# Key transposes moved from the attention projection to the first up projection of a two-layer decoder step

## The chip, the core and the metric

One Trainium2 chip, one of its cores. The core has five engines with a queue each: PE (TensorE: matmuls and transposes), DVE (VectorE), ACT (ScalarE), POOL (GpSimd) and SP (SyncE, which here only issues DMAs). The metric is the device time of one execution in microseconds (us). The kernel before takes 597.8 us, the median of three runs (597.74 to 598.03).

## The reference, cut to what matters

One inference step of a two-layer trunk, for a prompt of 256 tokens and for 8 samples of one token each, with the same weights. Layer 0 is sparse softmax attention (8 heads of 128), layer 1 a recurrent block; each is followed by a gated MLP of width 2816. The part that matters here:

```python
q, k, v, qi, ki, wi = attn_project(ap, pos_p, w_attn_in[j])      # prompt
o = dsa_prompt(q, k, v, qi, ki, wi)                              # softmax over 64 keys a query
hp = hp + o.reshape(bsz, s, QKV_W) @ w_attn_out[j]
kp.append(k); vp.append(v); kip.append(ki)                       # k and v are outputs too
q, k, v, qi, ki, wi = attn_project(asm, pos_s, w_attn_in[j])     # samples, cached keys
o = dsa_sample(q, k, v, qi, ki, wi, cache_k, cache_v, cache_kidx, j, page_table)
...
o, fb = conv_ffn(rmsnorm(hp, norm_ffn[i]), ..., *ffn)            # up projection, gate, down
```

The outputs `new_k_prompt` and `new_v_prompt` are token-major (a row is a token); the kernel computes both feature-major (a partition is a feature), so they have to be turned.

## The kernel before

All 264 tokens (256 of the prompt, 8 of the samples) stand beside each other in the free dimension, `T = 264`. Every projection is cut into units of 128 output features. A unit (`unit`, line 1501) is 24 f16 matmuls of 128x128 weights and 264 columns: 8 chunks of the contraction, each with high x high, high x low and low x high part. For each unit SP loads 512 KB of f32 weights into `stage` (line 451), ACT makes the high half (`hi`, line 592) and DVE the low half (`lo`, line 980). There are four stage slots, four weight slots and four PSUM banks `acc` that units take in turn, so unit u waits for the eviction of unit u - 4 (`bank_free`) and for its own low half. The PSUM banks A, B, C, E (`misc`) serve everything else.

Units 0 to 26 are the attention's input projection in the order of `ORDER` (lines 48, 49): k0 to k7 are units 17 to 24, v6 and v7 are 25 and 26. Units 27 to 34 are the output projection (`U_OUT` = 27), units 35 to 78 the first up projection (`U_UP[0]` = 35; gate and value units alternate). Each engine's order is written out by hand, as a loop over steps u, with work of the heads put between the units. The parts around the change:

- PE, step u: `unit(u)`, then `heads_of_step(u)`: turns of keys or values (`turn_token_major`, lines 1594 and 1595: two f32 transposes into bank B), `head_logits(u - 21)` (lines 1603, 1604), `turn_p(u - 23)` (lines 1610 to 1612, waits for POOL's normalised weights `p_norm`), `head_out(u - 25)` (lines 1620, 1621). The table `TURN_K` puts key h behind unit 19 + h; each turn waits for the rotated key (`roped`, from POOL, line 1990) and for ACT's copy of the turn before (`kv_kept`).
- Samples: DVE's `sample_dots` (line 1110), then at its step 21 the maxima and differences of the samples' logits (lines 1252 to 1254, `smx_done`); ACT takes the exponential (line 794), and PE turns the weights inside unit 23 (`turn_weights`, lines 1689 to 1693, at slot i = 8 of 16 between the matmuls). DVE spreads them (lines 1137, 1139, `pb_done`), and PE multiplies them with the gathered values inside units 24 and 25: `sample_values` (line 1641), one a slot, 16 in each unit, an f32 matmul of 128x128 weights and 8 columns that runs as two passes.
- ACT, step u: `after_heads(u)` holds `keep_turned` (line 688), the copy of a turned key or value out of PSUM; then `swap_halves(u)` (lines 700, 701), `exp_scores` (line 665), `hi` of a later unit.
- DVE, step u: `rope(u)` (lines 1060, 1061), `logits(u - 21)` (line 1093, `lg_max`), `sums` (line 1098), `lo` of a later unit. `head_logits(h)` on PE waits for `lg_max` of head h - 1.
- POOL, step u: the subtraction that ends the rotation (line 1990), gathers of the cache, the scaling of the softmax weights (line 2003, `p_norm`).
- First up projection: ACT's loop over j has the convolution's first tap (line 871), `hi`, the gelu (line 877), the high part of the product (line 862), `hi`. SP stores the turned keys and values (`store_kv`) behind the load of unit 38.

## Time and profile before

| | |
|---|---|
| median of three runs | 597.8 us (597.74 to 598.03) |
| profiled execution: device time | 598.23 us |
| profiled execution: span of the core | 596.4 us |
| around the span | 1.83 us |
| granted PE clock over the span | 0.997 |
| PE busy | 580.9 us (97%) |
| DVE busy | 460.9 us (77%) |
| ACT busy | 368.3 us (62%) |
| POOL busy | 217.1 us (36%) |
| DMA moved | 113.29 MB, mean 190 GB/s |

Busy time of an engine is the share of the span in which it had an instruction in flight. A PE matmul of 264 columns is listed with 276 ns, but the next one starts 0.112 us later: matmuls overlap, so costs on PE are read from the distance of two starts and not from the listed duration. In a timeline row the columns are start, duration, engine, line, operation, output<-inputs, shapes, count, and in brackets the idle time before it with what ended that. Times are counted from the start of the span.

### The profile page before, as it was taken

How to read it: one execution, taken by the hardware profiler on the slowest of the kernel's cores; microseconds unless marked ns; L12 is line 12 of the kernel's file. 1: busy time of each engine (PE TensorE's matmuls, PEld its weight loads, DVE VectorE, ACT ScalarE, POOL GpSimd, SP SyncE). 2: the span in 40 equal slices, each digit the busy share in tenths (PEclk: the TensorE clock that was granted, in tenths of full speed). 3: DMA queues.
4: the chain of work that ended last, by engine and by line, in shares of the span. 5: the costliest groups of instructions: out<-in, count | busy, mean ns of one | idle time of the engine just before them, and what ended most of it. 6: DMA issues, size and time to landing. Idle time of an engine off the chain costs nothing.

```text
span 596.4 us, 12726 instructions
## 1 busy us (share of the span) xinstructions
PE 580.9 (97%) x5015; PEld 502.7 (84%) x5015; DVE 460.9 (77%) x927; ACT 368.3 (62%) x625; POOL 217.1 (36%) x213
## 2 busy tenths in 40 slices
PE   7999998999999999999999999999999999999995
PEld 7888787988888888888888888787888888888885
DVE  4799899556887887788678897899887778785542
ACT  6974566576675656565555788655765666564322
POOL 4242328723254545451010112223544544432220
PEclk9999999999999999999999999999999999999998
DMA  9949668319776767688997862064766667778602
GB/s 266 262 130 264 197 179 267 108 56 300 235 201 193 203 188 203 190 233 235 262 272 212 237 172 72 1 177 140 211 197 195 197 192 201 230 214 240 183 9 74
DMA packets 205421, 113.29 MB, mean 190 GB/s; under 512 B 5561, under 2 KB 202217, under 8 KB 205337
## 3 DMA queue, kind: packets, MB, share of 16 engines
q1 hardware_dynamic: 203169, 106.33, 63.4%
q0 software_dynamic: 1680, 5.79, 2.9%
q8 instruction: 40, 0.66, 0.5%
q10 hardware_dynamic: 512, 0.35, 0.2%
q14 instruction: 20, 0.16, 0.1%
HBM read 108.83 MB, written 3.86 MB: 189 GB/s over the span
## 4 chain that ended last, share of the span: by engine, by line
PE 78%; DVE 15%; ACT 3%; issue 2%; POOL 1%; ACTq 0%; DVEq 0%; POOLq 0%
PE acc L1522 23%; PE acc L1519 23%; PE acc L1516 23%; DVE w_lo L980 5%; DVE area L1110 1%; ACT w_hi L592 1%; PE misc L1874 1%; PE acc L1703 1%; DVE scratch L1060 1%; PE acc L1705 1%; PE acc L1704 1%; PE acc L1542 1%; DVE area L1061 1%; PE misc L1641 1%; DVE aL L989 1%
## 5 line engine op out<-in xcount | busy, mean ns | idle before, releaser
L1516 PE MATMUL acc<-aH,w_hi 128*128 128x264 f16 (+1 forms) x888 | 245.1, 276 | 1.9 <-DVE aL L989 1.4
L1519 PE MATMUL acc<-aL,w_hi 128*128 128x264 f16 (+1 forms) x888 | 245.1, 276 | 0.0
L1522 PE MATMUL acc<-aH,w_lo 128*128 128x264 f16 (+1 forms) x888 | 245.0, 276 | 0.0
L980 DVE SCALAR_TENSOR_TENSOR w_lo<-stage,w_hi 128x1024 f16<-128x1024 f32 (+1 forms) x155 | 204.6, 1326 | 28.2 <-ACT w_hi L592 28.2
L592 ACT ACTIVATE w_hi<-stage 128x1024 f16<-128x1024 f32 (+1 forms) x155 | 171.2, 1110 | 32.7 <-PE acc L1522 25.2
L1516 PE MATMUL acc<-zH,w_hi 128*128 128x264 f16 x384 | 106.0, 276 | 0.0
L1519 PE MATMUL acc<-zL,w_hi 128*128 128x264 f16 x384 | 106.0, 276 | 0.0
L1522 PE MATMUL acc<-zH,w_lo 128*128 128x264 f16 x384 | 106.0, 276 | 0.0
L1516 PEld LDWEIGHTS acc<-aH,w_hi 128*128 128x128 f16 (+1 forms) x888 | 87.0, 98 | 15.9 <-DVE aL L989 1.9
L1519 PEld LDWEIGHTS acc<-aL,w_hi 128*128 128x128 f16 (+1 forms) x888 | 88.3, 99 | 13.5
L1522 PEld LDWEIGHTS acc<-aH,w_lo 128*128 128x128 f16 (+1 forms) x888 | 88.3, 99 | 12.6
L1979 POOL TENSOR_TENSOR scratch<-work,r0z 128x264 f32<-128x264 f32 x44 | 65.4, 1487 | 75.2 <-ACT work L877 75.2
L1977 POOL COPY ftail<-scratch 128x10 f32<-128x10 f32 x44 | 49.1, 1117 | 35.3 <-DVE scratch L1321 35.0
L871 ACT ACTIVATE work<-scratch,fprm 128x264 f32<-128x264 f32 x44 | 26.7, 607 | 48.6 <-DVE scratch L1321 48.4
L1321 DVE TENSOR_TENSOR scratch<-acc,rinv 128x264 f32<-128x264 f32 x44 | 19.0, 431 | 39.3 <-PE acc L1522 39.2
L1522 PEld LDWEIGHTS acc<-zH,w_lo 128*128 128x128 f16 x384 | 37.6, 98 | 5.6
L1516 PEld LDWEIGHTS acc<-zH,w_hi 128*128 128x128 f16 x384 | 37.6, 98 | 5.6
L1519 PEld LDWEIGHTS acc<-zL,w_hi 128*128 128x128 f16 x384 | 37.6, 98 | 5.6
L877 ACT ACTIVATE work<-work 128x264 f32<-128x264 f32 x44 | 18.6, 423 | 34.7 <-DVE work L1334 34.7
L1914 POOL TENSOR_TENSOR sqsum<-sqsum,sq 128x264 f32<-128x264 f32 x18 | 16.3, 905 | 58.9 <-ACT sq L612 58.7
L1990 POOL TENSOR_TENSOR area<-area,scratch 128x264 f32<-128x264 f32 x16 | 20.5, 1283 | 42.2 <-DVE area L1061 42.0
L604 ACT ACTIVATE aH<-hT,gcol 128x264 f16<-128x264 f32 x24 | 12.3, 514 | 33.1 <-DVE hT L1354 17.8
(416 smaller groups left out, 944.2 us busy)
## 6 DMA issues: line engine op xcount, KB each, us to landing
stage<-in_w_ffn_up SPq DMA_DIRECT2D x88, 512.0 KB, 4.7
stage<-in_w_ffn_down SPq DMA_DIRECT2D x32, 704.0 KB, 5.8
stage<-in_w_attn_in SPq DMA_DIRECT2D x22, 512.0 KB, 6.2
stage<-in_w_rec_in SPq DMA_DIRECT2D x16, 512.0 KB, 4.9
stage<-in_w_attn_out SPq DMA_DIRECT2D x8, 512.0 KB, 3.8
stage<-in_w_rec_out SPq DMA_DIRECT2D x8, 512.0 KB, 3.8
area<-in_w_attn_in SPq DMA_DIRECT2D x4, 512.0 KB, 4.8
area<-in_x_prompt SPq DMA_DIRECT2D x2, 512.0 KB, 5.1
```

Of the source, the lines that this page charges most:

```text
L592: nc.scalar.activation(halves_of(u)[0], stage[:, s, 0:n, 0:cols], ACT.Copy, scale=WSCALE).then_inc(hi_done, 1)
L871: nc.scalar.activation(c32[:, p, :], gs[:, p, :], ACT.Identity, scale=fprm[layer][:, FROW_W + 2, j:j + 1], bias=fprm[layer][:, FROW_B, j:j ...
L877: nc.scalar.activation(c32[:, p, :], c32[:, p, :], ACT.Gelu_apprx_tanh).then_inc(gelu_done, 1)
L980: v.scalar_tensor_tensor(low, stage[:, place_in_line(u) % 4, 0:n, 0:cols], WSCALE, high, ALU.mult, ALU.subtract).then_inc(lo_done, 1)
L1321: v.tensor_tensor(gs[:, p, :], acc[:, u % 4, 0:T], rinv[:], ALU.mult).then_inc(acc_read, 1)
L1516: t_.matmul(out, high[:, c, :], xH[:, x0 + c, :], start=first and c == 0, stop=False)
L1519: t_.matmul(out, high[:, c, :], xL[:, x0 + c, :], start=False, stop=False)
L1522: ins = t_.matmul(out, low[:, c, :], xH[:, x0 + c, :], start=False, stop=last and c == n - 1)
L1914: g.tensor_tensor(sqsum[:], sqsum[:], sq[:, c % 2, :], ALU.add).then_inc(ss_done, 1)
L1977: g.tensor_copy(ftail[:, :, j], gs[:, p, TP - 2:T]).then_inc(tail_copied, 1)
L1979: g.tensor_tensor(gr[:, p, :], c32[:, p, :], r0z[:], ALU.mult).then_inc(gr_done, 1)
L1990: g.tensor_tensor(dst, dst, rot[0:part, (before(u) + 1) % 2, :], ALU.subtract).then_inc(roped, 1)
```

## The change

- The eight turns of keys leave `TURNS`; `turn_token_major` and `keep_turned` are left with the eight values.
- PE turns key h inside unit 37 + 2h (the gate units of j = 1 to 8 of the first up projection) at slot i = 8, by `turn_key`: the same two f32 transposes, into bank A or B in turn, with a wait for the copy of key h - 2.
- ACT copies key h by `keep_key(h)` in its loop of the first up projection at j = h + 1, between the product's high part and the second `hi`.
- SP stores keys and values behind the load of unit 61 instead of unit 38.
- `turn_weights` moves inside unit 23 from slot 8 to slot 12.
- The samples' values of unit 24 go two to a slot in slots 8 to 15 instead of one to a slot in slots 0 to 15. Unit 25 keeps one a slot.

```diff
--- before.py
+++ after.py
@@ -73,9 +73,8 @@
 LAST_STEP = LG + 5 + 7
 INSIDE = 26
 VALUES_AT = 18
-TURN_K = (19, 20, 21, 22, 23, 24, 25, 26)
 TURN_V = (11, 12, 14, 15, 16, 17, 27, 28)
-TURNS = sorted([(TURN_V[h], "v", h) for h in range(H)] + [(TURN_K[h], "k", h) for h in range(H)])
+TURNS = [(TURN_V[h], "v", h) for h in range(H)]
 
 
 ROW_CONV_STATE = 0
@@ -521,7 +520,7 @@
                 for u in range(U_UP[layer], U_DOWN[layer]):
                     j, half = divmod(u - U_UP[layer], 2)
                     load(u, w_up[layer], j * P + half * DFF)
-                    if u == U_UP[0] + 3:
+                    if u == U_UP[0] + 26:
                         store_kv()
                 for u in range(U_DOWN[layer], U_DOWN[layer] + 2 * DC):
                     j, half = divmod(u - U_DOWN[layer], 2)
@@ -681,11 +680,14 @@
                 act.wait_ge(kv_turned, n + 1)
                 if at >= LG + 4:
                     act.wait_ge(o_mm, at - LG - 3)
-                if kind == "k" and h == 4:
-                    act.wait_ge(qb_read, 4)
-                tok = ktok if kind == "k" else vtok
-                bank = E if n == len(TURNS) - 1 else B
-                nc.scalar.copy(tok[:, :, h * P:(h + 1) * P], bank[:, TP:2 * TP].rearrange("p (t d) -> p t d", t=2)).then_inc(kv_kept, 1)
+                bank = E if n == H - 1 else B
+                nc.scalar.copy(vtok[:, :, h * P:(h + 1) * P], bank[:, TP:2 * TP].rearrange("p (t d) -> p t d", t=2)).then_inc(kv_kept, 1)
+
+            def keep_key(h):
+
+                act.wait_ge(kv_turned, H + h + 1)
+                bank = (A, B)[h % 2]
+                nc.scalar.copy(ktok[:, :, h * P:(h + 1) * P], bank[:, 0:TP].rearrange("p (t d) -> p t d", t=2)).then_inc(kv_kept, 1)
 
             def swap_halves(u):
 
@@ -877,6 +879,8 @@
                     nc.scalar.activation(c32[:, p, :], c32[:, p, :], ACT.Gelu_apprx_tanh).then_inc(gelu_done, 1)
                     if j:
                         split_z(j - 1)
+                    if layer == 0 and 1 <= j <= H:
+                        keep_key(j - 1)
                     if 0 < j < FC - 1:
                         hi(u + 5)
                 split_z(FC - 1)
@@ -1576,23 +1580,30 @@
             def turn_token_major(n):
 
                 at, kind, h = TURNS[n]
-                last = n == len(TURNS) - 1
+                last = n == H - 1
                 if last:
                     pe.wait_ge(so_done, 1)
                 elif at > LG + 4:
                     pe.wait_ge(o_lo, lows(at - LG - 5))
-                if kind == "k":
-                    pe.wait_ge(roped, before(U_K[h]) + 1)
-                else:
-                    pe.wait_ge(v_read, h + 1)
+                pe.wait_ge(v_read, h + 1)
                 if n:
                     pe.wait_ge(kv_kept, n)
                 if n == 0:
                     pe.wait_ge(sscore_kept, 1)
-                src = kT[:, h, :] if kind == "k" else vT[:, h % 2, :]
+                src = vT[:, h % 2, :]
                 bank = E if last else B
                 t_.transpose(bank[:, TP:TP + P], src[:, 0:P], ident)
                 t_.transpose(bank[:, TP + P:2 * TP], src[:, P:TP], ident).then_inc(kv_turned, 1)
+
+            def turn_key(h):
+
+                if h >= 2:
+                    pe.wait_ge(kv_kept, H + h - 1)
+                bank = (A, B)[h % 2]
+                t_.transpose(bank[:, 0:P], kT[:, h, 0:P], ident)
+                t_.transpose(bank[:, P:TP], kT[:, h, P:TP], ident).then_inc(kv_turned, 1)
+
+            KEYS_AT = [U_UP[0] + 2 * h + 2 for h in range(H)]
 
             def head_logits(h):
                 pe.wait_ge(roped, before(U_K[h]) + 1)
@@ -1639,6 +1650,11 @@
                 if h == 0:
                     pe.wait_ge(vg_in[j], 16)
                 t_.matmul(E[:, 64 + 8 * h:72 + 8 * h], vgat[:, j, h * P:(h + 1) * P], pb[:, j, h, :], start=j == 0, stop=j == 3)
+
+            def values_two_a_slot(i):
+
+                for n in (2 * i, 2 * i + 1):
+                    sample_values(n // 4, n % 4)
 
             def spread_queries():
 
@@ -1729,8 +1745,10 @@
                 if u == 3:
                     pe.wait_ge(x_kept, 2)
                 if u < U_OUT:
-                    if u in (24, 25):
-                        between = lambda i: sample_values(4 * (u - 24) + i // 4, i % 4)
+                    if u == 24:
+                        between = lambda i: values_two_a_slot(i - 8) if i >= 8 else None
+                    elif u == 25:
+                        between = lambda i: sample_values(4 + i // 4, i % 4)
                     elif u == 5:
                         between = lambda i: index_products() if i == 6 else None
                     elif u == 6:
@@ -1740,7 +1758,7 @@
                     elif u == 15:
                         between = lambda i: spread_queries() if i == 4 else None
                     elif u == 23:
-                        between = lambda i: turn_weights() if i == 8 else None
+                        between = lambda i: turn_weights() if i == 12 else None
                     elif u == INSIDE:
                         between = lambda i: heads_of_step(INSIDE) if i == 7 else None
                     else:
@@ -1831,6 +1849,8 @@
                 for u in range(u0, u0 + 2 * FC):
                     if u == u0 + 1:
                         unit_low_last(u)
+                    elif layer == 0 and u in KEYS_AT:
+                        unit(u, aH, aL, between=lambda i: turn_key(KEYS_AT.index(u)) if i == 8 else None)
                     else:
                         unit(u, aH, aL, ready=a_ready(k) if u == u0 else None)
                     if u == u0 + 1:
@@ -1851,7 +1871,7 @@
                 unit(u, zH, zL)
                 if u == U_OUT + SLOTS:
                     pe.wait_ge(st_kept, 2)
-                    pe.wait_ge(kv_kept, len(TURNS))
+                    pe.wait_ge(kv_kept, H)
                     for i in (1, 2):
                         t_.transpose(E[0:H * NS, i * P:(i + 1) * P], st[:, i, :], ident).then_inc(st_turned, 1)
             pe.wait_ge(smp_kept, 2)
```

## Rows read from the trace of the kernel before

**Rows 1.** The page: busy time of each engine, and the chain's shares by engine.
```profile
PE 580.9 (97%) x5015; PEld 502.7 (84%) x5015; DVE 460.9 (77%) x927; ACT 368.3 (62%) x625; POOL 217.1 (36%) x213
PE 78%; DVE 15%; ACT 3%; issue 2%; POOL 1%; ACTq 0%; DVEq 0%; POOLq 0%
```

**Rows 2.** Busy time by stretch: PE, PEld, DVE, ACT, POOL, granted clock, DMA share, GB/s.
```profile
86.00:98.00 12.00, 10.45 (x86) 8.32 (x83) 11.93 (x34) 6.16 (x11) 9.35 (x8) 1.00 0.77 222
...
210.00:240.00 30.00, 30.00 (x269) 26.10 (x267) 24.48 (x47) 18.49 (x30) 14.62 (x12) 1.00 0.68 196
```

**Rows 3.** The chain that ended last, 85 to 170 us: start, us, what.
```profile
94.52 0.34 DVE work L1093
...
97.50 0.61 DVE zL L1254
...
121.27 0.39 ACT scratch L712
```

**Rows 4.** Waits, 85 to 130 us: line, releaser, us in total, times, longest.
```profile
PE misc L1594 <- POOL area L1990: 1.5, 2, 1.2
...
PEld misc L1641 <- DVE mb L1139: 0.3, 1, 0.3
```

**Rows 5.** PE's timeline: a turn of a key without a wait, and step 23.
```profile
83.66 0.27 PE L1594 MATMUL misc<-ca,area 128*128 128x128 f32 x1
...
83.88 0.28 PE L1516 MATMUL acc<-aH,w_hi 128*128 128x264 f16 x1
...
98.16 0.43 PE L1689 MATMUL misc<-md,ones 8*128 8x64 f32 x2 [0.23 <-DVE zL L1254]
...
99.16 0.29 PE L1519 MATMUL acc<-aL,w_hi 128*128 128x264 f16 x1
...
100.99 0.30 PE L1594 MATMUL misc<-ca,area 128*128 128x128 f32 x1 [0.41 <-ACT area L688]
...
101.23 0.39 PE L1603 MATMUL misc<-area 128*128 128x128 f32 x2
...
102.22 0.28 PE L1516 MATMUL acc<-aH,w_hi 128*128 128x264 f16 x1
```

**Rows 6.** POOL's timeline: the softmax weights of head 0.
```profile
99.95 0.99 POOL L2003 TENSOR_SCALAR work<-work,prcp,r0tok 128x128 f32<-128x128 f32 x2 [0.34 <-DVE prcp L1098]
```

**Rows 7.** PE's timeline: one sample value between two matmuls of a unit.
```profile
103.25 0.28 PE L1641 MATMUL misc<-pb,area 128*128 128x8 f32 x2
103.39 0.27 PE L1519 MATMUL acc<-aL,w_hi 128*128 128x264 f16 x1
```

**Rows 8.** PE's timeline: f32 matmuls of 128x128 weights and one column, back to back.
```profile
588.80 0.50 PE L1824 MATMUL misc<-ones,sqsum 128*128 128x1 f32 x4
589.24 0.20 PE L1824 MATMUL acc<-ones,sqsum 128*8 128x1 f32 x2
```

**Rows 9.** DVE's timeline: the output of head 1 is split.
```profile
120.78 0.42 DVE L1102 TENSOR_TENSOR zL<-misc,zH 128x256 f16<-128x256 f32 x1
```

**Rows 10.** PE's timeline: steps 27 and 28, and the start of unit 40.
```profile
121.25 0.33 PE L1594 MATMUL misc<-ca,scratch 128*128 128x128 f32 x1
...
125.22 0.46 PE L1603 MATMUL misc<-area 128*128 128x128 f32 x2 [0.30 <-DVE nmx L1093]
...
165.69 0.28 PE L1522 MATMUL acc<-aH,w_lo 128*128 128x264 f16 x1
165.88 0.27 PE L1516 MATMUL acc<-aH,w_hi 128*128 128x264 f16 x1
```

**Rows 11.** ACT's timeline: the copy of a turned key, and the gelu of the up projection.
```profile
100.50 0.34 ACT L688 COPY area<-misc 128x256 f32<-128x256 f32 x1
...
222.93 0.42 ACT L877 ACTIVATE work<-work 128x264 f32<-128x264 f32 x1 [0.83 <-DVE work L1334]
```

**Rows 12.** DMA issues, 132 to 152 us and 205 to 240 us: count, KB, us to landing.
```profile
out_new_k_prompt<-area SPq DMA_DIRECT2D x2, 512.0 KB, 8.2
...
stage<-in_w_ffn_up SPq DMA_DIRECT2D x13, 512.0 KB, 4.6
```

## The prediction

> **What bounds the kernel now.** I read the page first: PE is busy for 97% of the span and carries 78% of the chain that ended last, DVE 15% [rows 1]. So I asked for busy time by stretch. In the first up projection PE has no idle time at all, 269 matmuls in 30 us or 0.112 us from start to start; in attention from 86 to 98 us it is DVE that is full (11.93 of 12 us) while PE leaves 1.5 us idle [rows 2]. The change takes work out of the stretch that DVE bounds and puts it where PE bounds. The chain shows the same: from 85 to 98.1 us every piece but one belongs to DVE (rotations, weight splits, the samples' dot products), up to L1254, which ends at 97.50 + 0.61 = 98.11; PE starts turn_weights at 98.16 [rows 3, 5]. Third, the waits: PE waits 1.5 us in two key turns for POOL's rotated key, 0.41 us in a third for ACT's copy, 0.3 us before the first sample value [rows 4, 5].
>
> **Price of a turn.** Where nothing is waited for, PE starts the first transpose at 83.66 and goes on with a matmul at 83.88: 0.22 us [rows 5]. Eight turns are 1.8 us, wherever they stand.
>
> **Up to turn_weights.** Without the turns of k0, k1 and k2 PE reaches step 22 about 2.5 us earlier (1.5 us of waits and three turns or more, 0.22 each, with a late start at each wait). That is not kept. head_logits(1) stands next and waits for DVE's maxima of head 0, whose last piece ends at 94.52 + 0.34 = 94.86 [rows 3]. DVE did not wait for PE on its way there, so this time stays. PE goes on at 95.0, has head_logits behind it 0.7 us later, starts unit 23 at 95.7 and has its 19 matmuls ahead of slot 12 issued at 95.7 + 19 x 0.112 = 97.8. L1254 still ends at 98.11, so turn_weights starts at 98.16, as before; DVE's chain absorbs everything until then. The exponential on ACT hangs on the same L1254, so the interrupted unit resumes at 99.16, as before [rows 5]. What is gained is the order: 5 matmuls are left behind slot 12, not 11. The unit ends at 99.16 + 5 x 0.112 = 99.72, not 100.39: 0.67 us earlier. Had only the keys moved, this gain would have been zero.
>
> **Step 23.** Before, the turn of k4 waits for ACT and the step runs from 100.39 to 102.22. From L1603 at 101.23 to unit 24 at 102.22 are 0.99 us, of which turn_p is 3 x 0.11, head_logits 0.66 [rows 5]. After, head_logits ends at 100.4, and turn_p(0) becomes the next late thing: it needs POOL's L2003, which ends at 99.95 + 0.99 = 100.94 [rows 6]. Its chain (maxima on DVE, exponential on ACT behind that of the samples, reciprocal on DVE) has no link to PE's earlier arrival. So turn_p starts at 101.0, unit 24 at 101.4: **0.83 us** gained in all.
>
> **Unit 24 and the values.** Slots 8 to 15 start 1.5 us into the unit, at 102.9, behind pb_done (102.5): the wait of 0.3 us goes [rows 4]. The price of two values in a slot is not in the trace. One value puts 0.14 us between two matmuls (103.25 to 103.39) [rows 7]. Back to back, f32 passes with 128 fresh weight columns and one column of data start 0.11 us apart (four in 0.44 us) [rows 8]: the load of the weights sets that pace, and a matmul of 264 columns hides one load only. A pair is four passes: three more at about 0.107 and the 0.03 that one value leaves of its 0.14 after its own second pass, 0.35 us against 2 x 0.14 = 0.28. So eight pairs cost **0.6 us** more than sixteen single values. The bounds: 0 if the price per value stays 0.14; 1.3 us if all four passes take 0.11 (0.44 a pair). I take the middle, as the row with adjacent passes is the nearest. The gain is now 0.83 + 0.3 - 0.6 = 0.53 us.
>
> The Trainium skill has a rule here that speaks against the pairing: in "TensorE: Matmul & The Clock Gate", sections "LDWEIGHTS" and "Weight-path perf modes", a weight load costs its columns over 1.2 GHz, and the fast load is off for FP32. For 128 columns that is an estimate of 0.107 us a pass, which the row of adjacent passes bears out at 0.11; by the rule alone a pair would be 0.32 + 0.03 = 0.35 us, the value of the sum.
>
> **Steps 24 to 28.** The turns of k5 and k6 go without anything behind them becoming late (POOL has the weights of heads 1 and 2 ready 1 to 2 us ahead of turn_p): 2 x 0.22 = 0.44 us, gain 0.97. The turn of k7 inside unit 26 is different. At step 27 PE already waits until 121.25 for DVE's L1102, which ends at 120.78 + 0.42 [rows 9, 10], and that chain starts in step 25 and does not get shorter. But the unit's end also releases ACT's copy of v7 (121.27, in the chain), from there the samples' output, a split and the maxima for which PE waits 0.30 us at 125.22 [rows 3, 10]; that wait shrinks by what the other grows. So k7 gives its 0.22 back two steps later: attention gains **1.2 us** (0.2 less if it doesn't).
>
> **The first up projection.** Eight turns inside units without a gap: **+1.8 us**. The only gap there, 0.19 us between starts where 0.11 is normal, at unit 40 (waiting for DVE's product of j = 0), is covered by the turns in units 37 and 39: -0.08 [rows 10]. ACT's eight copies of 0.34 us cost nothing: it idles 0.83 us before each gelu and more before each first tap [rows 11]; in the first iteration `hi` of unit 42 and its low half slip by 0.4 us, and the unit starts over 1 us later. If that cover were gone, each iteration could cost up to 0.34 us. The waits for kv_turned and kv_kept are met two units earlier. On SP the store's wait for sixteen copies stands behind the load of unit 61, which itself waits for a split of j = 9, after the last copy at j = 8: no wait. Its four stores of 512 KB stand ahead of the load of unit 62. A load is issued about 8.5 us ahead of its `hi` and lands in 4.6; a store in the busiest stretch took 8.2 us to land [rows 12]. So it comes just in time and the PE is covered by four split units more: 0, with 1 us as the upper bound. The freed place behind unit 38 hides nothing that PE waits for: 0.
>
> **The sum.** -1.2 + 1.8 - 0.1 = **+0.5 us**. The profiled execution would go from 598.2 (span 596.4) to 598.7; it lies 0.4 us above the median of the runs, and the median would go from 597.8 to **598.3 us**. PE has the same turns as before; the idle time that the turns filled in attention stays idle, since DVE sets the end there, while 0.6 us of weight loads are new.
>
> **Rivals.** (a) *DVE's chain is not stiff.* The long pieces on DVE beside POOL's could fall otherwise, and PE's idle time goes entirely: 1.5 + 0.41 + 0.23 + 0.3 + 0.3 = 2.7 us of waits, less 0.6 for the pairs and with 0.1 of the gap: -2.2 us, 595.6. Against it: the chain from 85 to 98.1 us never passes through PE. A weak form, half of it, is -1.1: 596.7. (b) *The pairs are free.* 0.14 a value as before: +0.5 - 0.6, or 597.7; for it speaks that one value's second pass is already listed 0.03 us behind the first, against it the row of adjacent passes. (c) *Slower: the stores collide with the weight loads of units 62 to 65.* 2 MB at the 0.68 share of DMA in use there. The place is the `hi` of unit 62 on ACT; it decides once the load lands over 8.5 us after its issue. If four loads are each some 3 us late, ACT's gelu and DVE's products fall behind and PE waits on the banks: 2 us, 600.3. Against it: before, the same stores with two more loads of 512 KB beside them held up ACT but not PE. With pairs at 0.44 and k7's turn not given back it is slower too: +0.5 + 0.7 + 0.2, 599.2.
>
> **How the numbers follow.** A measurement of this kernel can tell about 0.2%, 1.2 us, from no change; so same is 596.6 to 599.0. My forecast with its middle price 0.47; (b) 0.18, also inside same; (a) full or half 0.17, nearly all of it faster; (c) with the other slow case 0.18. Faster 0.16, same 0.66, slower 0.18. The range takes in the weak form of (a) and the upper pair price with k7's turn: 596.6 to 599.4; outside it are full (a) and (c).
>
> **What the profile after would show.** L1254 still ending near 98.1 and PE waiting some 2 us at head_logits(1) for nmx; turn_weights at 98.2; turn_p(0) released by L2003; about 0.35 us from the start of a pair to the next matmul; unit 40 about 0.7 us later than before, later units 0.2 us more for each turn, in all 0.5 us late at the end of the up projection and from there on unchanged. An L1254 that ends earlier, a pair at 0.28 us or a gap on PE behind unit 61 would prove steps wrong.

## The result, and the profile after

| | before | after |
|---|---|---|
| median of 16 runs each, us | 597.96 (597.49 to 598.38) | 598.79 (598.2 to 600.45) |
| profiled execution: device time, us | 598.23 | 598.98 |
| profiled execution: span, us | 596.4 | 597.1 |
| granted PE clock over the span | 0.997 | 0.996 |

The ratio after/before is 1.0015, with a 95% interval of [1.0009, 1.0022]: 0.8 us slower by the medians, clear of the noise but well under 2%. The page after, busy time of each engine and the chain's shares:

```profile
PE 581.1 (97%) x5015; PEld 503.3 (84%) x5015; DVE 460.0 (77%) x927; ACT 368.5 (62%) x625; POOL 215.0 (36%) x213
...
PE 77%; DVE 16%; ACT 3%; issue 2%; POOL 1%; ACTq 0%; DVEq 0%; POOLq 0%
```

As in [rows 1], with the same 5015 instructions on PE. Busy time by stretch, the two stretches of [rows 2]:

```profile
86.00:98.00 12.00, 9.88 (x83) 8.03 (x80) 11.93 (x35) 5.74 (x10) 9.14 (x8) 1.00 0.82 240
210.00:240.00 30.00, 29.95 (x267) 25.83 (x266) 24.49 (x47) 18.15 (x28) 13.60 (x11) 1.00 0.88 265
```

DVE is as full as before (11.93 of 12 us), PE has 0.6 us less to do beside it, and the up projection has a first gap. The timeline of DVE after, the last pieces ahead of `head_logits(1)` and of `turn_weights`:

```profile
94.55 0.08 DVE L1097 DVE_READ_ACCUMULATOR2_ANT nmx<- 128x1 f32 x1
...
97.19 0.67 DVE L1258 TENSOR_TENSOR zL<-misc,smx 8x512 f32<-8x512 f32 x1
```

The timeline of PE after, the same places up to the start of unit 24:

```profile
94.77 0.46 PE L1614 MATMUL misc<-area 128*128 128x128 f32 x2 [2.00 <-DVE nmx L1097]
...
97.92 0.43 PE L1705 MATMUL misc<-md,ones 8*128 8x64 f32 x2
...
100.77 0.33 PE L1621 MATMUL misc<-ca,work 128*128 128x128 f32 x1 [0.45 <-POOL work L2023]
...
101.15 0.28 PE L1520 MATMUL acc<-aH,w_hi 128*128 128x264 f16 x1
```

DVE's pieces end 0.23 to 0.25 us earlier than in [rows 3], no more than this execution's earlier start: its first f16 matmul begins at 13.34 us, that of before at 13.60, as the first loads landed otherwise. The time that PE saves waits 2.00 us for DVE at the logits of head 1, and `turn_weights` starts at 97.92 against 98.16 [rows 5], again the start's 0.26. After that `turn_p` waits for POOL, whose product stands here against [rows 6], in POOL's timeline after:

```profile
99.71 1.00 POOL L2023 TENSOR_SCALAR work<-work,prcp,r0tok 128x128 f32<-128x128 f32 x2 [0.34 <-DVE prcp L1102]
```

Unit 24 starts at 101.15 against 102.22 [rows 5]: 1.07, less 0.26, is 0.81 us gained. Unit 24 itself, its first two pairs and its last:

```profile
102.50 0.28 PE L1520 MATMUL acc<-aH,w_hi 128*128 128x264 f16 x1
102.61 0.51 PE L1652 MATMUL misc<-pb,area 128*128 128x8 f32 x4
102.98 0.27 PE L1523 MATMUL acc<-aL,w_hi 128*128 128x264 f16 x1
103.09 0.68 PE L1652 MATMUL misc<-pb,area 128*128 128x8 f32 x4
103.62 0.27 PE L1526 MATMUL acc<-aH,w_lo 128*128 128x264 f16 x1
...
106.44 0.51 PE L1652 MATMUL misc<-pb,area 128*128 128x8 f32 x4
106.80 0.27 PE L1526 MATMUL acc<-aH,w_lo 128*128 128x264 f16 x1
```

A pair takes 0.36 us to the next matmul (106.44 to 106.80, 102.61 to 102.98 with rounding); the second takes 0.53. It holds the first value that needs the last gather, which POOL issues at 95.49. The median of such gathers here is 7.8 us from issue to landing, so about 103.3 is an estimate for this one. In the up projection, a key turned inside unit 37, and the matmul of unit 40 at which PE had stood still before [rows 10]:

```profile
157.88 0.28 PE L1520 MATMUL acc<-aH,w_hi 128*128 128x264 f16 x1
157.99 0.27 PE L1603 MATMUL misc<-ca,area 128*128 128x128 f32 x1
158.10 0.27 PE L1604 MATMUL misc<-ca,area 128*128 128x128 f32 x1
158.21 0.28 PE L1523 MATMUL acc<-aL,w_hi 128*128 128x264 f16 x1
...
165.06 0.28 PE L1520 MATMUL acc<-aH,w_hi 128*128 128x264 f16 x1
...
225.66 0.28 PE L1526 MATMUL acc<-aH,w_lo 128*128 128x264 f16 x1
225.99 0.27 PE L1520 MATMUL acc<-aH,w_hi 128*128 128x264 f16 x1
```

A turn costs 0.22 us (157.99 to 158.21). The last two rows are new: 0.33 us from start to start where 0.11 is normal. ACT's timeline shows what is behind that:

```profile
221.93 1.06 ACT L591 ACTIVATE w_hi<-stage 128x1024 f16<-128x1024 f32 x1 [3.13 <-DMA stage<-in_w_ffn_up]
```

SP's queue:

```profile
209.11 0.58 SPq L469 DMA_DIRECT2D out_new_k_prompt<-area  x1
...
214.23 1.27 SPq L469 DMA_DIRECT2D out_new_v_sample<-smp  x1
215.54 1.45 SPq L450 DMA_DIRECT2D stage<-in_w_ffn_up  x2
```

The six stores hold SP from 209.11 to 215.5, the load of unit 62 is issued behind them, and ACT waits 3.13 us for it. ACT's late high half holds up DVE's low half, and with it DVE's product at L1310, which ends at 225.84 and empties the bank that unit 62 needs. PE's row in the trace of pairs_unit25, where the same gap is longer, names it:

```profile
228.09 0.27 PE L1520 MATMUL acc<-aH,w_hi 128*128 128x264 f16 x1 [0.23 <-DVE work L1310]
```

**One measure for all kernels.** Every one of these kernels has the same f16 matmuls in the same order (4467 rows of them are listed in each trace), so the nth one can be compared between two traces. The table gives its start less that of before, counted from each execution's own first f16 matmul (which lies between 12.83 and 13.60 us). Negative is earlier. This leaves out what the start itself gains or loses: after ends 0.98 later by this measure, but its span is only 0.7 longer, since it started 0.26 earlier. The columns: start of unit 24; of unit 25, behind the work of step 24; a matmul at 127 us, behind the last turn of attention; the first of unit 40 that waited before; the one behind the last key's turn (197 us); the one behind the new gap (226 us); far on in layer 1.

```
kernel           unit 24  unit 25  127 us  unit 40  197 us  226 us  layer 1
after             -0.81    -0.47   -0.91    -0.56   +0.76   +0.98    +0.98
keys_only         -0.83    +0.11   -0.33    +0.02   +1.34   +1.66    +1.65
samples_only      +0.09    +0.48   +0.47    +0.45   +0.45   +0.46    +0.45
weights_slot8     -0.80    -0.39   -0.82    -0.47   +0.85   +0.86    +0.87
no_turns_att      -0.82    -0.09   -0.53    -0.54   -0.54   -0.53    -0.38
no_turns_up       -0.81    -0.36   -0.80    -0.81   -0.81   -0.81    -0.66
stores_spread     -0.83    -0.67   -1.11    -0.75   +0.56   +0.57    +0.58
pairs_unit25      -0.87    +0.94   +1.53    +1.88   +3.20   +3.59    +3.59
short_dve         -2.40    -1.82   -2.26    -1.90   -0.59   -0.59    -0.59
four_early        -0.81    -0.48   -0.92    -0.56   -0.12   -0.11    -0.12
combined          -0.86    -0.54   -0.98    -0.62   -0.18   -0.18    -0.19
```

The row of after is the whole result: attention gains 0.91, the turns take 1.76 back with 0.09 of them covered by the old gap, the new gap takes 0.22. Nothing happens in the other 370 us.

The eight turns are not alike. Behind unit 24 the row of after gains 0.22 three times, once for each turn of k5, k6 and k7 (one of them is lost at step 27 and comes back at step 28): these three cost their full 0.22 before the change too, and moving them changes nothing. The five of k0 to k4 stood in the stretch that other engines bound. They cost five times 0.22, 1.10 us, in the up projection, and attention gives 0.25 back for them, pairs included. With -0.09 and +0.22 for the two gaps that is the 0.98.

Two smaller things vary from one execution to the next and have to be kept apart from the edits. The second pair of unit 24 waits 0.17 us for the last gather in after, nothing in stores_spread, 0.28 in no_turns_up and 0.34 in pairs_unit25, though the code up to there is the same. And the gap behind the stores is 0.32 in keys_only, while a second execution of the same kernel has none. The loss of 0.15 between the last two columns of no_turns_att and no_turns_up falls at one matmul, 332 us in; its cause stays open.

### The profile page after: what moved, and what is told of

It is laid out like the page before. It is cut to its first block, busy times and chain, and to the rows that moved or that the text cites. A ratio compares the mean times of both kernels' runs of the same rounds, so it can differ in the third digit from the quotient of the medians.

```text
span 597.1 us, 12715 instructions
## 1 busy us (share of the span) xinstructions
PE 581.1 (97%) x5015; PEld 503.3 (84%) x5015; DVE 460.0 (77%) x927; ACT 368.5 (62%) x625; POOL 215.0 (36%) x213
## 4 chain that ended last, share of the span: by engine, by line
PE 77%; DVE 16%; ACT 3%; issue 2%; POOL 1%; ACTq 0%; DVEq 0%; POOLq 0%
PE acc L1520 22%; PE acc L1526 22%; PE acc L1523 22%; DVE w_lo L984 5%; DVE area L1114 1%; PE misc L1894 1%; PE acc L1719 1%; DVE scratch L1064 1%; PE acc L1721 1%; PE acc L1720 1%; PE acc L1546 1%; ACT w_hi L591 1%; DVE area L1065 1%; PE misc L1652 1%; DVE aL L993 1%
## 5 line engine op out<-in xcount | busy, mean ns | idle before, releaser
L1997 POOL COPY ftail<-scratch 128x10 f32<-128x10 f32 x44 | 47.3, 1075 | 34.9 <-DVE scratch L1325 34.6
```

The source lines that it names most:

```text
L1997: g.tensor_copy(ftail[:, :, j], gs[:, p, TP - 2:T]).then_inc(tail_copied, 1)
```

## The experiments

The theory: up to unit 24 other engines' chains, DVE's above all, set when PE can go on, so what PE saves there is mostly idle time, while every turn costs its 0.22 us in the up projection. The rivals: the stretch of attention gives all of PE's waits back and something else eats the gain; the turns in the up projection are not what costs; the pairs or the stores decide.

Below, "median" is that of up to 12 runs with the highest and lowest behind it, and the ratio is to the kernel before on the same chip (medians there 597.76 to 597.94).

**no_turns_up.** No key is turned at all, in the layout of after.

```diff
-                    elif layer == 0 and u in KEYS_AT:
-                        unit(u, aH, aL, between=lambda i: turn_key(KEYS_AT.index(u)) if i == 8 else None)
...
-                        keep_key(j - 1)
```

> The changed kernel without the eight turns of keys in the first up projection and without their copies (new_k_prompt is not computed; everything else is). Theory (a turn costs its full 0.22 us where PE has no gap, and nothing else of the move costs more than the stores' 0.2 us): 8 x 0.22 = 1.8 us less than the changed kernel, less the 0.09 us of the gap at unit 40 that comes back, so about 0.9 us below the kernel before (ratio 0.9985). Rival (the turns are cheap there and the paired values are what costs): the time of the changed kernel less 0.5 us at most, 0.3 us above the kernel before or more.

Measured: 597.26 us (596.67 to 598.54), ratio 0.9991 [0.9982, 1.0000]. In the table it follows after to 127 us, 0.11 behind it by a longer wait for the gather, and then stays at -0.81 up to 226 us. There it is 1.79 ahead of after: eight turns of 0.22 are 1.76, the gap behind the stores, which it does not have, is 0.22, the old gap at unit 40, which stays here, takes 0.09 off, and the gather 0.11. The turns cost in full, as eight steps of 0.22 in after's own trace show as well; and even with none of the eight turns anywhere the kernel is only 0.7 us faster than before by the medians, 0.8 by the trace at 226 us. So before the change a turn cost on average at most 0.1 us where it stood, less than half of its 0.22. (This kernel leaves out the turned keys, so it doesn't compute `new_k_prompt`.)

**no_turns_att.** The same from the other side: the kernel before, without its eight key turns (the same output is left out).

```diff
-TURNS = sorted([(TURN_V[h], "v", h) for h in range(H)] + [(TURN_K[h], "k", h) for h in range(H)])
+TURNS = [(TURN_V[h], "v", h) for h in range(H)]
```

> The kernel before without the eight turns of keys and their copies, values and softmax weights where they were (new_k_prompt is not computed). Theory (DVE's chain up to L1254, POOL's L2003 and then pb_done hold PE back, so that most of the removed work turns into waiting): 0.9 us below the kernel before, not the 1.8 us of the turns plus 2 us of waits. The trace should show L1254 ending within 0.3 us of its old time, about 2 us of waiting at head_logits(1), and 1 us before the first sample value. Rival (PE sets the pace in attention too): 2.5 to 3.5 us below.

Measured: 597.52 us (597.02 to 603.16), ratio 1.0019 [0.9997, 1.0042]. The trace gains 0.82 up to unit 24 and keeps 0.53 at 127 us, less than expected, though eight turns and 1.9 us of waits for them were taken away. PE's waits from 86 to 130 us show why:

```profile
PE misc L1603 <- DVE nmx L1093: 2.0, 1, 2.0
PE misc L1641 <- DVE mb L1139: 0.9, 1, 0.9
PE misc L1689 <- DVE zL L1254: 0.8, 1, 0.8
```

All three are DVE: head 0's maxima, the samples' differences, the weights that it spreads. The rival, a gain of 2.5 us or more, is refuted. The wait for `mb` eats the whole gain of k0 to k4: earlier by 0.82 at unit 24, PE stands 0.88 at the first sample value and ends the unit 0.13 later than before. What is left at 127 us is the three turns of k5 to k7, 0.66 less 0.13.

**keys_only.** The keys' half of the change: weights at slot 8, values one to a slot.

```diff
-                    if u == 24:
-                        between = lambda i: values_two_a_slot(i - 8) if i >= 8 else None
...
+                    if u in (24, 25):
+                        between = lambda i: sample_values(4 * (u - 24) + i // 4, i % 4)
...
-                        between = lambda i: turn_weights() if i == 12 else None
+                        between = lambda i: turn_weights() if i == 8 else None
```

> The changed kernel with turn_weights back at slot 8 and the values of unit 24 back at one a slot: the move of the keys alone. Theory (unit 24 starts at the same time as in the changed kernel, since turn_p(0) waits for POOL either way; then the first value waits 1.0 us for pb_done, against 0.66 us for eight pairs in place of sixteen single values and 0.2 us for a late gather): about 0.2 us slower than the changed kernel, 1.0 us above the kernel before. Rival (the pairs are what makes the change slow): 0.6 us faster than the changed kernel, 0.2 us above the kernel before.

Measured: 599.5 us (598.62 to 602.88), ratio 1.0038 [1.0022, 1.0053]; the trace is 0.68 behind after. The same wait for `mb`, in PE's timeline of this kernel:

```profile
100.65 0.28 PE L1520 MATMUL acc<-aH,w_hi 128*128 128x264 f16 x1
101.80 0.39 PE L1652 MATMUL misc<-pb,area 128*128 128x8 f32 x2 [0.87 <-DVE mb L1143]
```

Unit 24 starts 0.83 early (as in after, 0.81) and has lost all of it by the start of unit 25 (+0.11), though k5's turn in between is gone too. Moving the keys alone gives 0.33 in attention and costs 1.66 in all, 0.32 of it in the gap behind the stores.

**samples_only.** The other half alone, on the kernel before.

```diff
-                    if u in (24, 25):
-                        between = lambda i: sample_values(4 * (u - 24) + i // 4, i % 4)
+                    if u == 24:
+                        between = lambda i: values_two_a_slot(i - 8) if i >= 8 else None
...
-                        between = lambda i: turn_weights() if i == 8 else None
+                        between = lambda i: turn_weights() if i == 12 else None
```

> Edit: the kernel before with the other half of the change alone: the weights are turned at slot 12 and the values go two at a time in unit 24; the keys are turned in attention as before. Theory (slot 12 changes the order only, since the step after it waits for GpSimd's second product anyway; the paired values cost 0.6 in unit 24, and the 0.3 wait for VectorE's mb at the first value goes): unit 24 starts as before and ends 0.3 later, median about 598.3, 0.3 above the kernel before. Rival (this half of the change is a gain by itself, and the keys' turns are what costs): 597.6 or less.

Measured: 598.55 us (597.95 to 605.89), ratio 1.0028 [1.0007, 1.005]. The trace is 0.45 behind before. Unit 24 starts no earlier (+0.09): what the later slot saves goes into the next key's turn, which waits for ACT's copy 0.92 us where it waited 0.41 before [rows 4, 5]:

```profile
100.45 0.30 PE L1594 MATMUL misc<-ca,area 128*128 128x128 f32 x1 [0.92 <-ACT area L688]
```

So this half is a loss too, and the rival (597.6 or less) is refuted. The halves do not add: 1.66 + 0.45 = 2.11, the whole is 0.98; without the gaps behind the stores it is 1.34 + 0.45 = 1.79 against 0.76. The pairs cost 0.4 by themselves, and beside the moved keys they save 0.6, since they start 1.5 us into the unit, behind `mb`. They are what lets the earlier start of unit 24 be kept.

**weights_slot8.** After, with `turn_weights` back at slot 8 and the pairs kept.

```diff
-                        between = lambda i: turn_weights() if i == 12 else None
+                        between = lambda i: turn_weights() if i == 8 else None
```

> The changed kernel with turn_weights back at slot 8 of unit 23, pairs kept. Theory (the 0.67 us by which unit 23 ends earlier with slot 12 is eaten by turn_p's wait for POOL's L2003, which is 0.45 us in the changed kernel's trace and follows 0.66 us of head_logits): within 0.1 us of the changed kernel. Rival (the later slot is worth its 0.67 us, as the prediction counted it first): 0.7 us slower than the changed kernel, 1.5 us above the kernel before.

Measured: 598.87 us (598.08 to 600.0), ratio 1.0014 [1.0005, 1.0023]. Unit 24 starts at -0.80 against -0.81. PE's timeline of this kernel, for the same places as after's above:

```profile
97.94 0.43 PE L1705 MATMUL misc<-md,ones 8*128 8x64 f32 x2 [0.80 <-DVE zL L1258]
...
100.84 0.27 PE L1621 MATMUL misc<-ca,work 128*128 128x128 f32 x1
```

At slot 8 PE waits 0.8 us for L1258 inside unit 23 and not at all for POOL's product behind it; at slot 12 it waits 0.45 for POOL. So two different paths, PE's own work behind L1258 and POOL's product, end within 0.1 us of each other, and taking one away uncovers the other. The slot is worth nothing here by that near tie, not by a rule.

**stores_spread.** After, with the four large stores behind the loads of units 61, 63, 65 and 67.

```diff
-                    if u == U_UP[0] + 26:
-                        store_kv()
+                    if layer == 0:
+                        store_kv(u - U_UP[0] - 26)
...
+                if at in (0, 2, 4, 6):
```

> The changed kernel with its four large stores behind the loads of units 61, 63, 65 and 67 and the two small ones behind unit 69, in place of all six behind unit 61. Theory (the 0.2 us gap on PE at 225.7 us comes from ACT waiting 3.1 us for a weight load that stands behind four stores): the wait for the load falls below 1 us, the gap goes, 0.2 us less than the changed kernel. Rival (the gap has another cause, the copies of keys on ACT among them): gap and time stay.

Measured: 598.55 us (598.01 to 600.22), ratio 1.0018 [1.0009, 1.0026]; ACT waits for no load there and PE's gap is gone, as expected. The trace is 0.41 ahead of after: 0.22 is the gap, 0.17 the wait for the gather, which this execution happens not to have. But nine profiled executions of these kernels store in one block behind the load of unit 61, and they show what decides. In six of them ACT waits 2.17 to 2.92 us for the load behind the stores and PE has no gap; in after, keys_only and pairs_unit25 it waits 3.13, 3.23 and 3.31 us, and PE stands for 0.22, 0.32 and 0.39. So in these nine a wait of 2.92 us is still covered and one of 3.13 is not, and the block of stores brings the load to just there, on one side or the other by the execution: keys_only has 3.23 us and the gap in one and 2.60 us and no gap in the other. By the medians the price can't be told from zero; in the profiled execution of after it is 0.22.

**pairs_unit25.** After, with the values of unit 25 in pairs too: the pair's price once more.

```diff
-                        between = lambda i: sample_values(4 + i // 4, i % 4)
+                        between = lambda i: values_two_a_slot(i) if i >= 8 else None
```

> The changed kernel with the values of unit 25 two to a slot in slots 8 to 15 as well; no wait for weights or gathers is near. This measures the price of a pair by itself. Theory (0.36 us a pair against 2 x 0.14 us): 8 x 0.08 = 0.6 us more between the first and the last matmul of unit 25, and 0.6 us more in all. Rival (a pair costs as much as two single values, and what unit 24 lost is waiting for the last gather): no difference.

Measured: 599.64 us (599.27 to 604.82), ratio 1.0043 [1.0024, 1.0063]. The median is 0.85 above that of after. The profiled execution (601.03 us) is 2.44 behind after at the end of unit 25. It holds 3.4 us at half of the granted clock, told of below, which are 1.7 us of that, and 0.1 more it had lost before the fall, mostly by a longer wait for the gather; 0.64 is left for eight pairs, against 8 x (0.36 - 0.28) = 0.64 by the price in unit 24. It also names what the second pair of unit 24 waits for, in PE's timeline of this kernel:

```profile
102.97 0.39 PE L1652 MATMUL misc<-pb,area 128*128 128x8 f32 x2 [0.17 <-DMA area<-in_cache_v,gix]
```

So the theory (pairs cost what they cost in unit 24) is borne out, to a tenth of a microsecond, as far as the 1.7 us of the fall are known.

**short_dve.** After, with the last block's eight dot products on DVE replaced by one copy. It leaves out those logits, so the samples' part of the output isn't computed.

```diff
+                if j == 3:
+                    ins = v.tensor_copy(qk[:, j, :], qk[:, j - 1, :])
-                for h in range(H):
+                for h in range(H if j < 3 else 0):
```

> The changed kernel with the eight dot products of DVE's last block of cached rows replaced by one copy of 8 columns (those rows get the logits of the block before, so the samples' outputs are wrong). It takes 1.6 us out of DVE's chain ahead of L1254 and nothing from PE. Theory (this chain is what PE waits for at steps 22 and 23): L1254 ends 1.3 to 1.7 us earlier, PE's wait at head_logits(1) shrinks from 2.0 to about 0.5 us, and the whole is 1.3 to 1.7 us faster than the changed kernel. Rival (PE, ACT or POOL sets the pace and DVE is only busy): less than 0.5 us.

Measured: median 599.04 us (596.58 to 605.33), ratio 1.0024 [1.0000, 1.0047]; the five runs at a granted clock of 0.996 or more are at 596.58 to 597.39. L1260, the last piece of DVE's chain (L1258 in after), ends 1.58 us earlier than in after, and the trace is 1.59 ahead of it at the start of unit 24. At 127 us it is 1.35, as the values now wait longer for the last gather. PE's wait at `head_logits(1)` is

```profile
PE misc L1616 <- DVE nmx L1097: 0.4, 1, 0.4
```

instead of 2.0. PE follows DVE's chain one to one up to unit 24, which shows directly that DVE bounds this stretch. By the medians nothing is gained: five of the 12 runs were over 600 us; see below.

**four_early.** After, with k0 to k3 turned in attention again, at the steps where PE is idle, and k4 to k7 in units 37 to 43.

```diff
+TURN_K = (20, 21, 22, 23)
...
-            KEYS_AT = [U_UP[0] + 2 * h + 2 for h in range(H)]
+            KEYS_AT = [U_UP[0] + 2 * h + 2 for h in range(H - EARLY_K)]
```

> The changed kernel with the turns of k0 to k3 back in attention, each one step later than in the kernel before (steps 20 to 23), so that they fall into the waits of steps 22 and 23; ACT copies k2 already in step 22. k4 to k7 stay in the first up projection, units 37 to 43. Theory (2.5 us of waiting at these two steps hold four turns for nothing, while each costs 0.22 us in the up projection): 0.9 us less than the changed kernel, equal to the kernel before within 0.2 us. Rival (a turn costs its 0.22 us wherever it stands): the time of the changed kernel.

Measured: 598.02 us (597.3 to 606.55), ratio 1.0047 [1.0011, 1.0082]. The trace is 1.09 ahead of after: at 127 us it is level with it (-0.92 against -0.91), so four turns fit into the idle time at no cost, and 0.88 us less is paid behind. The other 0.22 is the gap behind the stores, which this execution doesn't have (ACT waits 2.67 us). PE's wait at head 1 falls from 2.00 to 0.96.

**combined.** four_early with the spread stores, and the first four values of unit 24 one to a slot.

```diff
-                for n in (2 * i, 2 * i + 1):
+                for n in ((i - 6,) if i < 10 else (2 * i - 16, 2 * i - 15)):
```

> Edit: k0 to k3 are turned in attention at steps 20 to 23 (as in the run that filled the idle time), k4 to k7 in up units 37 to 43, the stores spread over the up projection's loads, and the samples' values in unit 24 one to a slot at first and two to a slot from slot 10. Theory (TensorE's idle time at the logits of the last block is filled, worth 1.09 in the trace; the spread stores give 0.22 of start distance; the later pairs no longer wait for the last gather, up to 0.1): 1.35 to 1.4 below the changed kernel in the trace, median about 597.4, 0.5 below the kernel before, as long as the granted clock stays at 1.00. Rival (the idle time only moves on: the next wait, for the second block's dots, takes it back): within 0.3 of the changed kernel, 598.5 to 598.8. Second rival (clock): runs with a mean granted clock under 0.995 come at 600 or more, and with enough of them the median is over 599.

Measured: 598.07 us (597.19 to 605.5), ratio 1.0027 [1.0001, 1.0053]; the seven runs at a granted clock of 0.996 or more have a median of 597.38, 0.4 below before's 597.76. In the trace it is 1.16 ahead of after, 0.2 less than expected: the 0.22 for the spread stores was counted twice, since the 1.09 of four_early already was without the gap. The rival of a returning wait is refuted, the second rival (the clock) came true in part: 599.1 to 605.5 in the five runs at 0.995 or less. It is 0.2 ahead of before in the trace and not faster in the median.

**four_early_look and keys_only_look.** One more profiled execution each, to see where the clock goes.

> The kernel with four keys turned in attention and four in the up projection once more, for one look. Theory (slower executions are those in which the granted clock falls to half level in the stretch of the last heads and the samples' values, 92 to 110 us): where the time is over 600, the windows show 0.5 there and 1.00 in both projections after it, and the time lost is that stretch's matmuls at twice their duration. Rival (the clock falls somewhere else, or in small drops over the whole run): no window of 92 to 110 us is below 0.95 in such an execution. Where the time is 597 to 598.5, all windows are at 1.00 and nothing is told apart.

> The kernel with the keys' turns moved alone (weights turned at slot 8, values one to a slot) once more, for one look at the clock. Theory: as for the other look, a fall in 92 to 110 us if the time is over 601; at 599 to 600 every window after 20 us is at 1.00, and PE waits about 1 us for VectorE's mb at the first value, as in its first profile. Rival: the lower mean clock of the slow runs lies in the projections.

Measured: 598.77 us at a clock of 0.995, and 598.83 at 0.998. The second shows nothing new: the clock is at 1.00 in every window from 20 to 580 us and PE waits 0.9 us for `mb`. The first holds a fall. Windows of that execution, as in [rows 2]:

```profile
104.00:106.00 2.00, 2.00 (x24) 1.97 (x24) 0.73 (x1) 0.00 (x0) 2.00 (x3) 1.00 0.18 51
106.00:107.00 1.00, 1.00 (x7) 1.00 (x7) 0.00 (x0) 0.50 (x2) 0.84 (x3) 0.59 0.92 224
107.00:109.00 2.00, 2.00 (x11) 1.65 (x11) 1.26 (x5) 1.98 (x6) 1.14 (x2) 0.50 0.49 145
109.00:110.00 1.00, 1.00 (x11) 0.93 (x10) 1.00 (x4) 1.00 (x5) 0.66 (x1) 0.70 0.03 8
110.00:116.00 6.00, 6.00 (x62) 5.75 (x62) 1.57 (x8) 2.23 (x7) 3.10 (x6) 1.00 0.29 87
```

The granted clock is at half, 1.2 of 2.4 GHz, from about 106.2 to 109.6 us, and full before and after. The theory's place is right, the size smaller than it expected: this run is 1.0 us above the median of the seven runs of four_early at a clock of 0.996 or more (597.75), not over 600. By the nth matmul, against the first profiled execution of that kernel, it loses 1.6 us between 105.6 and 109.7, which is 3.4 us at half speed.

## Why the prediction was right, and where it was off

Forecast: 598.3 us, between 596.6 and 599.4, most likely within 0.2% of before. Measured: 598.79, ratio 1.0015 [1.0009, 1.0022]. The mechanism stood in the main; its sum was +0.5 against +0.98 in the trace. Step by step:

- *Price of a turn, 0.22:* shown twice, 157.99 to 158.21, and 1.79 us for eight in no_turns_up.
- *DVE's chain absorbs everything up to `turn_weights`:* as predicted; 2.00 us of waiting for `nmx` (I had said "some 2 us"), `turn_weights` at 97.92 where 98.16 less the earlier start of 0.26 makes 97.90. short_dve shows the cause.
- *Slot 12 is worth 0.67 and `turn_p` then waits for L2003 (L2023 after), 0.83 in all:* the sum is right (0.81), and PE does wait for POOL, but the slot has no part in the gain; that the number came out right by this step is luck. With the slot at 8 unit 24 starts just as early (-0.80), without any wait for POOL. "Had only the keys moved, this gain would have been zero" holds for the end of unit 23, of which it was said, and misleads on unit 24: keys_only has the same -0.83 there, since k4's turn goes with its wait for ACT.
- *Unit 24: the wait of 0.3 goes, pairs cost 0.6:* the pair was sized right, 0.36 against 0.35, 8 x (0.36 - 0.28) = 0.64. Missed was the second pair's wait of 0.17 for the last gather, shown by name in pairs_unit25 and anywhere from nothing to 0.34 by the execution. The unit lost 0.56, not 0.3, so 0.25 was left at its end and not 0.53. This is one of the two terms that were off.
- *k5 and k6 give 0.44, k7 gives 0.22, takes it back and returns it two steps later:* as predicted. From the end of unit 24 (-0.25) the trace goes to -0.91 in three steps of 0.22, stands at -0.70 while PE waits for DVE's split of head 1 (L1106 after) and is at -0.91 again at 127 us; the wait of 0.30 us at 125.22 [rows 10] is no longer listed. Attention gains 0.91 where the forecast had 1.2. What the forecast didn't draw from this step is that these three turns cost the same in both places, so that only the five ahead of them could lose or win.
- *Up projection +1.8, gap of unit 40 -0.08:* 1.76 and -0.09. The sign given for it, "unit 40 about 0.7 us later than before", contradicts the forecast's own terms: -1.2, two turns and -0.08 make 0.84 earlier. It is 0.56 earlier.
- *Stores and loads 0, with 1 us as bound:* the second term that was off. The load behind the stores did not come "just in time": ACT waits 3.13 us, four split units are not quite enough, and PE stands for 0.22 behind unit 61, which the forecast itself had named as a sign that a step was wrong. Rival (c) named the place, the victim and the way it reaches PE, by a bank that DVE empties late; its price was 2 us, the trace has 0.22.
- *Rival (a), DVE's chain is not stiff:* refuted by the 2.00 us of idle time and by no_turns_att. *Rival (b), free pairs:* refuted, 0.36.

The two terms, 0.29 in attention and 0.22 behind the stores, less 0.05 for turns and the old gap, are the difference between -1.2 + 1.8 - 0.08 = 0.52 and 0.98. Both missed the same way; that the time still lies well inside the range owes something to their being small. On the pair: the Trainium skill's rule in "TensorE: Matmul & The Clock Gate", sections "LDWEIGHTS" and "Weight-path perf modes", by which each pass pays its 128 weight columns and FP32 gets no fast load, gave 0.35 us as an estimate; the trace agrees with 0.36.

What the forecast left out is the clock. It had no term for an execution in which the granted clock falls, and such executions are in the medians and above all in the intervals of the kernels here.

## What to carry to other kernels

Work that stands beside another engine's chain may already be free: ask what each piece costs where it is (here nothing or next to it for the five turns up to unit 24, the full 0.22 us for the three behind) before moving it to where the engine has no idle time (0.22). When a step comes earlier, list everything it reads, the slow gather and the vector that another engine spreads as well as the wait that the page shows, because each of them is the next wait. And two halves of a change have to be priced together: the keys alone cost 1.66 us, the samples' half alone 0.45, both 0.98.

## What the runs showed of the hardware

**The clock can fall inside a stretch that looks busy.** In two traces (four_early_look above, pairs_unit25) the granted clock drops to half right behind the eight pairs of unit 24. The windows of pairs_unit25:

```profile
105.00:106.00 1.00, 1.00 (x13) 0.98 (x12) 0.00 (x0) 0.00 (x0) 1.00 (x2) 1.00 0.13 37
106.00:106.50 0.50, 0.50 (x6) 0.50 (x5) 0.00 (x0) 0.00 (x0) 0.42 (x2) 0.56 1.09 216
106.50:107.00 0.50, 0.50 (x4) 0.50 (x5) 0.00 (x0) 0.00 (x0) 0.42 (x2) 0.50 0.94 270
...
109.50:110.00 0.50, 0.50 (x6) 0.44 (x5) 0.50 (x4) 0.50 (x2) 0.10 (x2) 1.00 0.19 49
```

PE is listed as busy without a gap ahead of it, for over 5 us in four_early_look and for 3 us in pairs_unit25. What it did right ahead of the fall were the pairs, 32 f32 passes with eight columns of data each and the 12 f16 matmuls between them. The pairs alone don't bring the fall: of the other twelve traces eight hold pairs in unit 24, and none of the twelve has a stretch of 10 us between 10 and 590 us with a granted clock below 0.995. In PE's timeline of four_early_look the head's logits behind the pairs show the half clock, where the same two instructions take 0.39 and 0.60 us at full clock (0.22 and 0.43 from start to start, here 0.43 and 0.85):

```profile
106.24 0.64 PE L1624 MATMUL misc<-area 128*128 128x128 f32 x2
106.67 1.06 PE L1625 MATMUL misc<-area 128*128 128x256 f32 x2
```

The Trainium skill, "TensorE: Matmul & The Clock Gate", section "Part 1: The HAM clock gate", has two levels only, 1.2 and 2.4 GHz, and puts the fall down to how busy PE has been; the two levels agree with 0.50 and 1.00 here (0.56 to 0.70 where a window holds both), while PE's listed busy time of 1.00 did not foretell the fall.

**It touches how often a run takes over 600 us, not the fastest runs.** Of the kernel before none of 109 runs was above 598.9 us, and 93 of them with a known clock were at 0.996 or more. Over 600 us were 1 of 16 runs of after, 4 of 12 of keys_only and of no_turns_att, 5 of 12 of four_early (604.3 to 606.6, at 0.982 to 0.985) and of short_dve, 3 of 12 of pairs_unit25, 2 of 12 of combined, 1 of 11 of samples_only, 1 of 12 of stores_spread, none of 11 of no_turns_up and of weights_slot8. All of those over 600 had a mean granted clock of 0.994 or less. Neither the long wait at head 1 (samples_only doesn't have it) nor the pairs (keys_only has none) is needed for it. What a run of 604 us looks like inside was not caught in a trace, so where it loses some 6 to 7 us stays open; so does which of the edits makes the falls likelier.
